# Seven-product up projections in the first block, with a ring of weight cells

**Trace summary.** How to read it: one execution, slowest core, us unless ns; L and a number is a source line. 1 busy time by engine, 2 the same in 40 slices (tenths; PEclk the granted TensorE clock), 3 DMA queues, 4 the chain that set the end, 5 groups by cost and what they waited for, 6 DMA issues and landing times. The chain is left out here.

```text
span 2414.8 us, 29460 instructions
## 1 busy us (share of the span) xinstructions
PE 2371.4 (98%) x11832; PEld 1900.5 (79%) x11832; DVE 1034.8 (43%) x1906; ACT 956.0 (40%) x1338; POOL 1049.1 (43%) x831
## 2 busy tenths in 40 slices
PE   8999999999999999999999999999999999999997
PEld 6777688888877767888888769888889779788887
DVE  4687531121348865221126445322225768322224
ACT  5345542232343455332235455422124485322223
POOL 4435244454444253444545453443444334444442
PEclk9999999999999999999999999999999999999999
DMA  5223122323222121323233212322332312322331
GB/s 167 76 62 106 36 96 96 105 88 105 83 93 88 53 97 53 105 88 105 89 104 101 87 36 71 105 84 90 105 98 95 105 53 88 105 90 85 105 105 53
DMA packets 139624, 214.40 MB, mean 89 GB/s; under 512 B 7776, under 2 KB 66272, under 8 KB 139232
## 3 DMA queue, kind: packets, MB, share of 16 engines
q1 hardware_dynamic: 139488, 212.51, 27.1%
HBM read 208.30 MB, written 2.10 MB: 87 GB/s over the span
## 5 line engine op out<-in xcount | busy, mean ns | idle before, releaser
L273 POOL TENSOR_TENSOR w_lo<-raw,w_hi 128x512 fp32r<-128x512 f32 (+1 forms) x776 | 992.3, 1313 | 1312.4 <-ACT w_hi L263 1312.1
L311 PE MATMUL ps<-h_hi,w_hi 128*128 128x512 f32 x1696 | 683.2, 403 | 11.3 <-POOL w_lo L273 11.1
L311 PE MATMUL ps<-h_hi,w_lo 128*128 128x512 f32 x1696 | 663.6, 391 | 0.0
L311 PE MATMUL ps<-h_lo,w_hi 128*128 128x512 f32 x1696 | 663.2, 391 | 0.0
L263 ACT ACTIVATE w_hi<-raw 128x2048 fp32r<-128x2048 f32 (+2 forms) x205 | 362.3, 1781 | 569.1 <-PE ps L311 443.8
L311 PE MATMUL ps<-hid_hi,w_hi 128*128 128x512 f32 x992 | 391.7, 395 | 4.7 <-DVE hid_lo L946 2.7
L311 PEld LDWEIGHTS ps<-h_hi,w_hi 128*128 128x128 f32 x1696 | 318.6, 188 | 92.7 <-issue 18.3
L311 PE MATMUL ps<-hid_hi,w_lo 128*128 128x512 f32 x992 | 387.2, 390 | 0.0
L311 PE MATMUL ps<-hid_lo,w_hi 128*128 128x512 f32 x992 | 387.0, 390 | 0.0
L311 PEld LDWEIGHTS ps<-h_lo,w_hi 128*128 128x128 f32 x1696 | 318.4, 188 | 70.1 <-issue 5.6
L311 PEld LDWEIGHTS ps<-h_hi,w_lo 128*128 128x128 f32 x1696 | 318.0, 187 | 70.5 <-issue 0.4
(11 more groups left out here) (302 smaller groups left out, 2800.8 us busy)
## 6 DMA issues: line engine op xcount, KB each, us to landing
raw<-in_w_up SPq DMA_DIRECT2D x32, 1024.0 KB, 5.3
raw<-in_w_down SPq DMA_DIRECT2D x32, 1024.0 KB, 5.0
raw<-in_ffn_w_gate SPq DMA_DIRECT2D x44, 512.0 KB, 4.0
raw<-in_ffn_w_up SPq DMA_DIRECT2D x44, 512.0 KB, 5.0
raw<-in_w_in SPq DMA_DIRECT2D x20, 1024.0 KB, 5.0
raw<-in_ffn_w_down SPq DMA_DIRECT2D x20, 1024.0 KB, 5.0
raw<-in_w_out SPq DMA_DIRECT2D x8, 1024.0 KB, 5.4
raw<-in_ev_w_in SPq DMA_DIRECT2D x8, 1024.0 KB, 5.3
```

Of the source, the lines that this page charges most:

```text
L273: pool.tensor_tensor(w_lo[slot.buf][:, k, 0:slot.width], raw[r][:, k, 0:slot.width], w_hi[slot.buf][:, k, 0:slot.width].bitcast(F32), ALU. ...
L311: mm = pe.matmul(o, lh, rh, start=first and q == 0, stop=last and q == 2, skip_group_check=True)
```

**Old kernel.**

| | before |
|---|---|
| median of 3 runs | 2417.49 us |
| profiled execution: span | 2414.8 us |
| granted TensorE clock, mean | 0.997 of full speed |
| PE busy | 2371.4 us (98%) |
| DVE, ACT, POOL busy | 1034.8, 956.0, 1049.1 us |
| PE idle, put down to a GpSimd weight rest (L273) | 12.0 us, longest 8.2 us |
| PE idle between 225 and 570 us (the MLP of the first layer and what surrounds it) | 1.4 us on VectorE (L946), 0.5 us on VectorE (L1633), 0.5 us on ScalarE (L1451) |

**Task.**

```python
D_FF = 4 * D_MODEL                      # 4096
def hybrid_layer(x, ...):
    ...
    x = x + mixed @ w_out
    h = rms_norm(x, mlp_norm_w)
    return x + jnp.square(jax.nn.relu(h @ w_up)) @ w_down
```

**Modification.** The first 512 hidden features of a layer are computed as before. Of each of the other seven chunks of 512, the up projection is done in two halves of 256 columns, each as a 2 by 2 product of halves (1024 features in two halves, 256 columns in two, 512 tokens in two) in the Strassen-Winograd form: seven unit products of 4 x 128 rows, 128 columns and 256 tokens, three passes each. VectorE makes four sums of weight quarters for each half, and once a layer four sums of activation quarters. The products are added up in PSUM where that can be, and elsewhere by ScalarE (a copy of the first product) and VectorE. Split weights live in a ring of 14 cells of one 512-wide row each, freed one by one. The down projection of a chunk runs after the up projection of the next.

```diff
-        CH1, CH2 = D_FF // D, D_FF2 // 512
+        CH1, CH2 = D_FF // 512, D_FF2 // 512
...
+            pl.up, pl.down = [st.group(cols(a["w_up"][L], [(0, 512)]), KV, 0)], []
+            half = 1
+            for c in range(1, CH1 + 1):
+                if c < CH1:
+                    pl.up.append(st.quarters([a["w_up"][L][:, 512 * c + 256 * i:512 * c + 256 * i + 256] for i in range(2)], half))
+                    half = 1 - half
+                pl.down.append([])
+                for n in range(2):
+                    pl.down[-1].append(st.group(cols(a["w_down"][L], [(512 * n, 512)], 512 * (c - 1)), [KT], half))
+                    half = 1 - half
...
+        turn_of_cells = [(b, k) for b in range(2) for k in range(KT)] + [("more", i) for i in range(6)]
...
+        def units_sum(dve, s, n0, n1):
...
+            s1, s2, s3, s4 = (unit(cell_f[slot.cells[i]]) for i in SUMS)
+            w11, w12, w21, w22 = (quarter(s, i, j) for i in range(2) for j in range(2))
+            for n in range(n0, n1):
+                i = SUMS[n]
+                if slot.free[i] is not None:
+                    dve.wait_ge(sems[slot.free[i][0]], slot.free[i][1])
...
+                o, p, q, op = ((s1, w21, w22, ALU.add), (s2, s1, w11, ALU.subtract), (s3, w11, w21, ALU.subtract),
+                               (s4, w12, s2, ALU.subtract))[n]
+                sg["sum_done"].by(dve.tensor_tensor(o, p, q, op))
...
+        def quarter_tiles(pe, g, n_u, t_ready):
...
+            for i in range(2):
+                slot = st.slots[gr.first + i]
+                for n, (a_hi, a_lo) in enumerate(moving):
+                    bank = U_BANK[n]
+                    pe.wait_ge(sems["lo_split"], slot.split - UNITS + n + 1)
...
+                    if i == 0 and t_ready is not None and n in (1, 2, 3, 6):
+                        pe.wait_ge(*at(t_ready, {1: 1, 2: 2, 3: 3, 6: 4}[n]))
+                    if n == 4:
+                        pe.wait_ge(*at("p1_copied", n_u + i + 1))
+                    if n == 5:
+                        pe.wait_ge(*at("p5_added", n_u + i + 1))
+                    if n == 6:
+                        pe.wait_ge(*at("p7_added", n_u + i + 1))
+                    o = ps[:, HALF * gr.half + bank, 256 * i:256 * i + 256]
+                    whi, wlo = unit(slot.hi(n)), unit(slot.lo(n))
+                    for k in range(4):
+                        mm = passes(pe, o, whi[:, k, :], wlo[:, k, :], a_hi[:, k, :], a_lo[:, k, :],
+                                    k == 0 and n < 4 and i == 0, k == 3)
```

The order of the work, TensorE first, then ScalarE and VectorE:

```diff
+                def down(j):
+                    pe.wait_ge(*at("hid_lo_done", HALF * (j + 1)))
+                    for g in pl.down[j]:
+                        rest(tiles_of(g, FEAT, hid_hi, hid_lo, k0=HALF * (j % 2)))
...
+                for j in range(1, CH1):
+                    quarter_tiles(pe, pl.up[j], 2 * (j - 1), "t_done" if j == 1 else None)
+                    down(j - 1)
+                down(CH1 - 1)
...
+                for k in range(DB):
+                    sg["hf_done"].by(act.activation(hf[k // 4][:, k % 4, :], x[:, k, :], ACT.Copy, scale=pl.pre_mlp.gain(k)))
+                ua = u_slot(1)
+                units_hi(act, ua, 0, 1)
+                t_high(0)
+                t_high(1)
+                units_hi(act, ua, 1, 3)
+                t_high(2)
+                t_high(3)
+                units_hi(act, ua, 3, 6)
+                rstd_act(act, pl.n_mlp, rstd)
+                units_hi(act, ua, 6, 7)
+                units_hi(act, ua + 1, 0, 3)
+                for n in range(4):
+                    hidden(n)
+                for j in range(1, CH1):
+                    ua = u_slot(j)
+                    units_hi(act, ua + 1, 3, 7)
+                    p1_copy(j, 0)
+                    rows_hi(act, ua + 2, 0, 4)
+                    rows_hi(act, ua + 3, 0, 3)
+                    p1_copy(j, 1)
+                    rows_hi(act, ua + 3, 3, 4)
+                    for n in range(4):
+                        squared(j, n)
+                    if j < CH1 - 1:
+                        units_hi(act, ua + 4, 0, 7)
+                        units_hi(act, ua + 5, 0, 3)
...
+                ua = u_slot(1)
+                dve.wait_ge(*at("hf_done", DB))
+                t_total(0)
+                t_total(1)
+                units_sum(dve, ua, 0, 2)
+                t_total(2)
+                t_total(3)
+                units_sum(dve, ua, 2, 4)
+                for n in range(4):
+                    t_low(n)
+                units_sum(dve, ua + 1, 0, 2)
+                dve.wait_ge(sems["rstd_ready"], pl.n_mlp.i + 1)
+                for n in range(4):
+                    dve.wait_ge(sems["bank_ready"], HALF * pl.up[0] + n + 1)
...
+                    if n >= 1:
+                        low(n - 1)
+                low(3)
+                for j in range(1, CH1):
+                    ua = u_slot(j)
+                    units_sum(dve, ua + 1, 2, 4)
+                    if j >= 2:
+                        for m in range(4):
+                            add_out(pl.down[j - 2][1], m, 4 + m)
+                    middle(j, 0)
+                    middle(j, 1)
+                    ends(j)
+                    if j < CH1 - 1:
+                        units_sum(dve, ua + 4, 0, 4)
+                    for n in range(4):
+                        quad_low(j, n)
+                    for m in range(4):
+                        add_out(pl.down[j - 1][0], m, m)
+                    if j < CH1 - 1:
+                        units_sum(dve, ua + 5, 0, 2)
```

More of the change, by code:

```diff
@@ L37 @@
 HALF = 4
+UNITS = 7
+SUMS = (1, 2, 3, 5)
+SINGLE = {0: (0, 0), 4: (0, 1), 6: (1, 1)}
+U_BANK = (0, 1, 3, 2, 0, 1, 2)
 T_IDENT, T_ONES, T_MEAN, T_LOGC, T_CAUSAL, T_POOL = 0, 128, 256, 384, 896, 1408
@@ L119, in place, with two @@
             return t
+        def two(t):
+            return t[:].rearrange("p (b t) -> p b t", b=2)
         x = place("x", [P, DB, S])
@@ L154, in build, with more_cell @@
             w_lo.append(place(f"w_lo{i}", [P, KT, 512], F32R, where=off + 8192))
+        raw_u = [place(f"raw_u{i}", [P, 8, 256], where=t_off[f"raw{i}"]) for i in range(RING)]
+        t_hi = place("t_hi", [P, 4, 4, 256], F32R, where=region)
+        t_lo = place("t_lo", [P, 4, 4, 256], F32R, where=region + 16384)
+        t_sum = place("t_sum", [P, 4, 4, 256], where=region + 16384)
+        hf = [place("hf0", [P, 4, S], where=t_off["hid_hi"] + 8192), place("hf1", [P, 4, S], where=t_off["hid_lo"] + 8192)]
+        cell_hi, cell_lo, cell_f = {}, {}, {}
+        for b in range(6):
+            w_f = place(f"w_f{b}", [P, KT, 512], where=t_off[f"w_lo{b}"])
+            for k in range(KT):
+                cell_hi[b, k], cell_lo[b, k], cell_f[b, k] = w_hi[b][:, k, :], w_lo[b][:, k, :], w_f[:, k, :]
+        def more_cell(name, i, off_hi, off_lo):
+            cell_hi[name, i] = place(f"c_hi_{name}{i}", [P, 512], F32R, where=off_hi)[:]
+            cell_lo[name, i] = place(f"c_lo_{name}{i}", [P, 512], F32R, where=off_lo)[:]
+            cell_f[name, i] = place(f"c_f_{name}{i}", [P, 512], where=off_lo)[:]
+        for i in range(5):
+            more_cell("more", i, region + 32768 + 4096 * i, region + 32768 + 4096 * i + 2048)
+        more_cell("more", 5, t_off["pT_more"], t_off["stat"])
+        for i in range(8):
+            more_cell("t", i, region + 2048 * i, region + 16384 + 2048 * i)
+        assert region + 32768 + 5 * 4096 <= 229368
+        turn_of_cells = [(b, k) for b in range(2) for k in range(KT)] + [("more", i) for i in range(6)]
+        u_q = [two(t) for t in (tmp[0][:], tmp[1][:], sq[0][:], sq[1][:])]
+        u_p1, u_p16 = two(p_more), two(rs2)
         ident = tab[:, T_IDENT:T_IDENT + P]
@@ L186, in __init__, with hi, lo, released @@
                 self.width = sum(n for _, _, n in pieces)
-                self.buf = self.free = None
+                self.buf, self.cells, self.free = None, None, [None] * rows
+                self.quarters = False
+            def hi(self, k):
+                return cell_hi[self.cells[k]]
+            def lo(self, k):
+                return cell_lo[self.cells[k]]
+            def released(self, k):
+                return self.unit_end[k] if self.quarters else self.used
         class Group:
@@ L200, in __init__ @@
                 self.parts = 0
+                self.units = self.sums = 0
                 self.hi_at = self.lo_at = self.load_at = 0
@@ L238, in pair, with quarters @@
                 return g
+            def quarters(self, srcs, half):
+                first, g = len(self.slots), len(self.groups)
+                for i, src in enumerate(srcs):
+                    s = len(self.slots)
+                    self.need[s % RING] += 16
+                    self.rows += UNITS
+                    slot = Slot([(src.rearrange("(k p) c -> p k c", p=P), 0, 256)], UNITS, self.need[s % RING],
+                                None, self.rows)
```

(195 more changed lines are left out.)

61 lines of the change are left out of this document (41 added, 20 removed).

**Outcome.** The kernel needs nearly the same time, 0.28% more.

| | before | after |
|---|---|---|
| median | 2417.49 us (7 runs, 2416.89 to 2419.47) | 2425.03 us (7 runs, 2424.22 to 2425.49) |
| ratio to before, 95% interval | | 1.0028 [1.0018, 1.0039] |
| profiled execution: span | 2414.8 us | 2422.4 us |
| granted TensorE clock, mean | 0.997 | 0.993 |

The account below looks back on a forecast made before the run. The prediction took TensorE to bound the kernel where the change acts, in the first block's up and down projections. It set 32 us gained against 29 us given back, giving 2414 us, range 2397 to 2429 us.

Parts of the forecast that it names:

- The wait at the first Strassen chunk: First Strassen chunk of each layer: TensorE waits some 13 us for the first product's copy, 26 us in all.
- Steady chunks: Later Strassen chunks: the second half's copy comes about when TensorE wants it; 3 us lost over the twelve chunks.
- The gain of 2.3 us a chunk: Up projection: 168 matmuls every 0.116 us replace 96 every 0.227; 2.3 us less per chunk, 14 times, 32 us.
- The way to the slower side: Preparation and steady copies: VectorE and GpSimd overlap through the whole preparation, each steady copy 0.5 us late; 2428 us.

**Why the prediction was right in its mechanism and wrong in the sum.**

The forecast was 2414 us, 32 us gained by fewer matmuls and 29 us given back by waits; measured were 2425.0 us, 7.5 more than before. The waits cost about what was forecast; the gain set against them fell short by 13 us. The main cause of the slower kernel is the wait for the first product's copy in the first Strassen chunk of each layer: 20.9 us of idle TensorE, and some 3 us more lost to the lower clock behind it. With only the order of the work on ScalarE and VectorE changed at that point, and the buffers that the new order needs, the kernel took 2408.2 us, 17 us less, and was faster than before.

- *The wait at the first Strassen chunk, 13 us a layer.* Right in place and cause; that the size came near is in part luck. VectorE's preparation, slowed while GpSimd works, reached the plain group's banks at 334.7 us (forecast 335), the copy came at 344.3 (forecast 347), TensorE wanted it at 334.2 (forecast 334). The idle time was 10.4 us and not 13. The rest of the 12.2 us by which the chunk was longer than the later ones is the granted clock, which stood at 0.50 to 0.52 for some 3 us behind the wait and which the forecast did not count: 24.3 us in all against 26. The slowing by GpSimd is plain in the trace: an instruction of 512 elements from two SBUF inputs took 0.68 us alone and 1.78 beside GpSimd.
- *Steady chunks, 3 us over twelve of them, since the second half's copy would come about when TensorE wanted it.* Nearly nothing: one chunk of 20.7 us, 0.7 us in all.
- *The gain of 2.3 us a chunk, 32 us.* This is the step that failed. It took 0.116 us for a matmul of 256 tokens from one stretch of the second block and put every new matmul at that pace. Other stretches of the same kernel show 0.119 and 0.120, and the new chunks run at 0.119: 21.76 - 19.95 = 1.81 us a chunk, 25.3 us in all. The weights of the stretch that was read start 96 bytes past a multiple of 128; with them moved to a multiple it ran at 0.120 too.
- *What the forecast put at nothing.* Its sum has no term for the down projections. They got slower, though their matmuls are the same: 21.76 to 22.0 to 22.3 us a chunk, 3.0 us a layer, because the new cells start 32 or 96 bytes past a multiple of 128, and a matmul of 512 tokens with such weights starts every 0.233 us instead of 0.227. With the free region moved up by 32 bytes, cells there give 0.227 us again. The trace of the kernel before had the same two paces side by side in its second block. The net gain of fewer matmuls was thus 25.3 - 6.0 = 19.3 us and not 32.
- *The way to the slower side, 2428 us.* It had VectorE's preparation lie wholly beside GpSimd's work, 39 us in place of 21, and the steady copies 0.5 us late. By its own figures that is 36 us more for the two layers and 3 for the copies, some 2453 us. It did not come: VectorE was done with the preparation at 334.7 us.

The sum with measured terms: 19.3 gained, 24.3 and 0.7 lost, 5.7 us slower in the MLPs, which their windows show (2.5 and 3.2 us). About 2 us more lie outside the MLPs; 0.9 of them is one more wait in the attention of the second layer, which the kernel before has in its first layer too, and the rest was not explained.

What was not shown: how much of the 24.3 us hangs on the slowing of VectorE by GpSimd, and how much on the order alone. The new order removed 21.9 us of the chunk's excess without lightening either engine, and gave some 7 us back in the first down projection.

**What to carry to other kernels.**

Before a change that pays by fewer matmuls, read the pace of the new shape at several places of the trace, and keep the worst: here 3% of a matmul was a fifth of the expected gain. A pipeline that is balanced in its steady state can still lose its whole gain at its first turn, so follow each in-order queue through that turn and put what TensorE wants next ahead of what it wants later. Where the same matmul has two paces, look at the start addresses of its weights and of its tokens.

**What the runs showed of the hardware.**

With 128 by 128 weights of 4 bytes, and tokens that start at a multiple of 128 bytes, matmuls start 0.227 us apart for 512 tokens and 0.120 for 256 when the weights start at such a multiple too, and 0.233 and 0.116 when they start 96 bytes past one. With 256 tokens it is not the weights alone: the same weights gave 0.118 us with tokens 96 bytes past a multiple and 0.120 after the tokens had been moved to one. The kernel before took 2411.0 instead of 2418.0 us when 32 bytes of padding were put in front of the region that holds three weight buffers of the second block and working tiles.

With weights and tokens at a multiple of 128 bytes two half-length matmuls cost more than a full one: 0.240 against 0.227 us, so seven products in place of eight would save 7.5% and not 12.5% of a projection; the chunks here, at 0.119, saved 8.3%.

After some ten idle microseconds the granted clock read 0.50 to 0.52 in the next 3 us of work, in both layers, and 0.99 to 1.00 in the 2 us after that. With the first product copied early, the clock read 0.59 over 5 us in the first layer behind waits of 1.9 us in all, and 1.00 in the second behind waits of 2.6 us; what made the difference was not found.
